# Opening stage of a two-layer diffusion trunk: unread products in idle time, one weight pair loaded ahead of two slabs, and products of two tiles taken weight part by weight part

### Which function is being tuned?

```python
sh1, sc1, g1, sh2, sc2, g2 = split(silu(c) @ ada_w[i] + ada_b[i], 6)    # same for c_ctx
a_lat = h * (1 + sc1) + sh1                  # 512 latent tokens x 1024
a_ctx = hc * (1 + csc1) + csh1               # 256 context tokens x 1024
p = a @ w_in                                 # attention projection, f32
...                                          # attention, norm, ConvFFN, then a layer of gated linear attention
```

### Which lines change?

The load order of the opening becomes ada_w[1], ada_w[0], x of pair 0, ada_w[3], ada_w[2], slab 0, slab 1, x of pair 1, then pairs 2 and 3 (each ada_w[2m+1], ada_w[2m], x). TensorE makes products of ones that nothing reads: five before the spreading, three after it, nine between the first and second shift stage. ScalarE rounds slabs 0 and 1 after the second modulated tile instead of ahead of the first, and VectorE subtracts them after x_lo of the second tile instead of ahead of the first pair's biases. TensorE takes tiles 0 and 1 against w_hi of both slabs first and against w_lo afterwards; the other tiles as before.

```diff
--- before.py
+++ after.py
@@ -410,15 +410,27 @@
                 sp.dma_start(ada_w[slot][:, :, :].rearrange("p a b -> p (a b)"), ada_in[n]).then_inc(ada_in_sem[slot], 16)
 
 
-            for m in range(KT // 2):
-                for j in (2 * m + 1, 2 * m):
-                    sp.dma_start(ada_w[j][:, :, :].rearrange("p a b -> p (a b)"), (first_in[m] if j % 2 == 0 else ada_in[FIRST_PAIRS[j]])).then_inc(
-                        ada_first[j], 16)
-                    if j % 2 == 1:
-                        sp.dma_start(h_res[:, 2 * m:2 * m + 2, :], x_in[:, 2 * m:2 * m + 2, :]).then_inc(x_loaded[m], 16)
-                if m == 0:
-                    slab_load(0, 0)
-                    slab_load(1, 1)
+            def first_load(j):
+
+                source = first_in[j // 2] if j % 2 == 0 else ada_in[FIRST_PAIRS[j]]
+                sp.dma_start(ada_w[j][:, :, :].rearrange("p a b -> p (a b)"), source).then_inc(ada_first[j], 16)
+
+            def x_load(m):
+
+                sp.dma_start(h_res[:, 2 * m:2 * m + 2, :], x_in[:, 2 * m:2 * m + 2, :]).then_inc(x_loaded[m], 16)
+
+            first_load(1)
+            first_load(0)
+            x_load(0)
+            first_load(3)
+            first_load(2)
+            slab_load(0, 0)
+            slab_load(1, 1)
+            x_load(1)
+            for m in (2, 3):
+                first_load(2 * m + 1)
+                first_load(2 * m)
+                x_load(m)
             slab_load(2, 2)
             slab_load(3, 3)
             sp.dma_start(rope[:, :, :], rope_in).then_inc(sem["const_in"], 16)
@@ -570,10 +582,6 @@
                         if n == KT - 1:
                             last.then_inc(sem["slab_done"], 1)
 
-            def modulated(count):
-
-                return [(k, sem["x_ready"], KT * count + k + 1) for k in range(KT)]
-
             def first_modulated(base, c, tokens):
 
                 out_of = (lambda slot: pm[slot ^ base % 2]) if base != S_GLA else (lambda slot: pm[slot])
@@ -638,13 +646,21 @@
                     for _ in range(IDLE_PRODUCTS[tokens]):
                         pe.matmul(pm[1][:, 512:512 + P], eye[:, :], eye[:, :], start=True, stop=True)
 
+            def idle_products(count):
+
+                for _ in range(count):
+                    pe.matmul(pm[3][:, 256:256 + P], ones[:, 0:1].to_broadcast([P, P]), ones[:, 0:1].to_broadcast([P, P]), start=True,
+                              stop=True)
+
             pe.wait_ge(sem["ones_done"], 2)
+            idle_products(5)
             pe.wait_ge(sem["rep_in"], 16)
             for c in range(2):
                 for a in (0, 512):
                     last = pe.matmul(pm[c][:, a:a + 512], ones[0:1, 0:1].to_broadcast([1, P]), cond_rep[0:1, c, a:a + 512],
                                      start=True, stop=True)
                 last.then_inc(sem["rep_spread"], 1)
+            idle_products(3)
             pe.wait_ge(sem["cond_done"], 1)
 
 
@@ -661,14 +677,38 @@
                                          cond[:, k:k + 1, :].to_broadcast([P, P // 2, 2]), start=(k == 0), stop=(k == KT - 1))
                     last.then_inc(sem["ada_done"], 1)
 
-            def first_pairs(k):
-
-                if k % 2 == 0:
-                    for m in ((0, 1) if k == 0 else (k // 2 + 1,)):
-                        if m < KT // 2:
-                            first_shift(m)
-
-            first_slabs(0, x_hi, x_lo, TOK, modulated(0), before=first_pairs)
+            first_shift(0)
+            idle_products(9)
+            first_shift(1)
+
+            def first_product(w, x, slot, k):
+
+                for at, a, b in pieces(TOK):
+                    last = pe.matmul(pm[slot][:, at:at + b - a], w[slot][:, k * P:(k + 1) * P], x[:, k, a:b],
+                                     start=(k == 0 and w is w_hi and x is x_hi), stop=(k == KT - 1 and w is w_lo))
+                return last
+
+            for k in range(2):
+                pe.wait_ge(sem["x_ready"], k + 1)
+                for slot in range(2):
+                    if k == 0:
+                        pe.wait_ge(sem["split_hi"], slot + 1)
+                    first_product(w_hi, x_hi, slot, k)
+                    first_product(w_hi, x_lo, slot, k)
+            for slot in range(2):
+                pe.wait_ge(sem["split_lo"], slot + 1)
+                for k in range(2):
+                    first_product(w_lo, x_hi, slot, k)
+            for k in range(2, KT):
+                if k in (2, 4):
+                    first_shift(k // 2 + 1)
+                pe.wait_ge(sem["x_ready"], k + 1)
+                for slot in range(2):
+                    first_product(w_hi, x_hi, slot, k)
+                    first_product(w_hi, x_lo, slot, k)
+                    last = first_product(w_lo, x_hi, slot, k)
+                    if k == KT - 1:
+                        last.then_inc(sem["slab_done"], 1)
 
             def head_squares(h):
 
@@ -1039,8 +1079,6 @@
             for c in range(2):
                 act.wait_ge(sem["rep_spread"], c + 1)
                 act.activation(cond_rep[:, c, :], pm[c][:, :], ACT.Silu).then_inc(sem["rep_done"], 1)
-            for s in range(2):
-                split(s, s)
 
             def modulate(n, c, tokens):
 
@@ -1078,6 +1116,9 @@
                                           bias=mods[:, 0, SH1 + n, c:c + 1], scale=mods[:, 0, SC1 + n, c:c + 1])
                 last.then_inc(sem["mod_f"], 1)
                 high_part(n, 0, TOK)
+                if n == 1:
+                    for s in range(2):
+                        split(s, s)
 
             def copy_qkv(s, i, u, src):
                 act.activation(tile_for(qkv[:, bass.ds(s, 1), :].rearrange("p a b -> p (a b)")), bank_of(src), ACT.Copy).then_inc(sem["psum_free"], 1)
@@ -1568,7 +1609,7 @@
                     first_scale(m, half)
                     if m > 0:
                         first_low(2 * m - 2 + half)
-                if m == 0:
+                if m == 1:
                     for s in range(2):
                         rest(s, s)
                 for half in range(2):
```

### Where does the old version spend its time?

One profiled execution on the slowest core, in us unless ns is written; L12 is line 12 of the kernel. 1 busy time (PEld: TensorE's weight loads), 2 busy tenths in 40 slices (PEclk: granted clock), 3 DMA queues, 4 the chain that ended last, 5 costly groups with the idle time before them and its releaser, 6 DMA issues.

```text
span 1681.8 us, 23525 instructions
## 1 busy us (share of the span) xinstructions
PE 1628.5 (97%) x8768; PEld 1460.0 (87%) x8768; DVE 1116.2 (66%) x1795; ACT 700.6 (42%) x1087; POOL 109.5 (7%) x94
## 2 busy tenths in 40 slices
PE   7999999999999999999999998999989999999997
PEld 6998777899999999999999986877767788888885
DVE  6688766486888668875785656176775663564466
ACT  4211655336333223332334665255544543343345
POOL 0200000033000000000001400000002100000002
PEclk9999999999999999999999999999999999999998
DMA  9344200041334333443332112100123233333322
GB/s 369 117 153 141 73 1 1 17 140 45 127 124 135 121 132 112 139 137 122 104 99 85 51 50 75 49 26 26 39 69 94 77 98 101 96 92 100 100 87 75
DMA packets 37346, 159.79 MB, mean 95 GB/s; under 512 B 4146, under 2 KB 4402, under 8 KB 31122
## 3 DMA queue, kind: packets, MB, share of 16 engines
q1 hardware_dynamic: 37266, 158.70, 28.8%
HBM read 156.59 MB, written 2.10 MB: 94 GB/s over the span
## 4 chain that ended last, share of the span: by engine, by line
PE 89%; DVE 3%; ACT 3%; issue 2%; DMA 1%; POOL 1%; SPq 0%; ACTq 0%; DVEq 0%; POOLq 0%
PE pm L547 55%; PE pm L529 5%; PE pm L789 4%; PE pm L877 4%; PE pm L971 3%; PE pm L718 3%; PE pm L567 2%; PE pm L744 2%; PE pm L697 2%; PE pm L924 2%; PE pm L731 1%; PE pm L907 1%; DMA ada_w<-first_ada 1%; POOL x_lo L2108 1%; PE pm L659 1%
## 5 line engine op out<-in xcount | busy, mean ns | idle before, releaser
L1490 DVE TENSOR_TENSOR w_lo<-raw,w_hi 128x1024 fp32r<-128x1024 f32 x185 | 230.8, 1250 | 327.0 <-ACT w_hi L1032 283.3
L1032 ACT ACTIVATE w_hi<-raw 128x1024 fp32r<-128x1024 f32 x171 | 181.3, 1060 | 547.8 <-PE pm L547 460.2
L547 PE MATMUL pm<-x_hi,w_hi 128*128 128x384 f32 (+1 forms) x1272 | 372.9, 351 | 6.0 <-DVE w_lo L1490 6.0
L547 PE MATMUL pm<-x_hi,w_lo 128*128 128x384 f32 (+1 forms) x1272 | 372.1, 350 | 0.0
L547 PE MATMUL pm<-x_lo,w_hi 128*128 128x384 f32 (+1 forms) x1272 | 371.9, 350 | 0.0
L547 PEld LDWEIGHTS pm<-x_hi,w_hi 128*128 128x128 f32 x1272 | 232.2, 188 | 21.1 <-DVE w_lo L1490 6.6
L547 PEld LDWEIGHTS pm<-x_hi,w_lo 128*128 128x128 f32 x1272 | 232.5, 188 | 14.2
L547 PEld LDWEIGHTS pm<-x_lo,w_hi 128*128 128x128 f32 x1272 | 232.6, 188 | 14.0
L2126 POOL TENSOR_TENSOR sum<-sum,sq_t 128x768 f32<-128x768 f32 (+1 forms) x28 | 46.8, 1672 | 941.3 <-ACT sq_t L1173 941.3
L1516 DVE CUSTOM_DVE_ANT_0 ada_w<-ada_w,cond_rep 128x1024 f32<-128x1024 f32 x80 | 102.5, 1281 | 0.0
L547 PE MATMUL pm<-hid_hi,w_hi 128*128 128x384 f32 (+1 forms) x330 | 98.7, 353 | 0.3 <-DVE w_lo L1490 0.3
(11 more groups left out here) (261 smaller groups left out, 2771.9 us busy)
## 6 DMA issues: line engine op xcount, KB each, us to landing
raw<-slabs SPq DMA_DIRECT2D x185, 512.0 KB, 3.6
ada_w<-ada SPq DMA_DIRECT2D x44, 1024.0 KB, 4.9
ada_w<-first_ada SPq DMA_DIRECT2D x4, 1024.0 KB, 19.0
raw<-gates SPq DMA_DIRECT2D x8, 512.0 KB, 3.6
h_res<-x SPq DMA_DIRECT2D x4, 768.0 KB, 17.1
out<-h_res SPq DMA_DIRECT2D x8, 256.0 KB, 2.0
rope<-rope SPq DMA_DIRECT2D x1, 512.0 KB, 23.7
level_f<-level SPq DMA_DIRECT2D x1, 448.0 KB, 4.5
```

What stands on the lines that cost most here:

```text
L547: last = pe.matmul(out_p[:, at:at + b - a], w[slot][:, ks], x[:, k, a:b], start=(k == 0 and w is w_hi and x is hi), stop=(k == tiles - 1 a ...
L1032: act.activation(w_hi[nxt % 2][:, :], raw[nxt % 4][:, :], ACT.Copy).then_inc(sem["split_hi"], 1)
L1490: dve.tensor_tensor(w_lo[nxt % 2][:, :], raw[nxt % 4][:, :], w_hi[nxt % 2][:, :].bitcast(FP32), ALU.subtract).then_inc(sem["split_lo"], 1)
```

### How long did it take before?

| quantity | before |
|---|---|
| median of three runs | 1685.47 us |
| the profiled execution's own time | 1684.68 us |
| span of its trace | 1681.8 us |
| TensorE busy, whole span | 1628.5 us (97%) |
| VectorE / ScalarE busy, whole span | 1116.2 / 700.6 us |
| moved by DMA, 13.2 to 22.5 us | 411 to 435 GB/s |
| spreading the conditioning vectors (L645), 8 matmuls | 3.73 to 10.89 us |
| the four shift stages (L659), 32 matmuls each, start and length | 13.21: 5.90; 22.49: 3.84; 30.36: 3.73; 38.09: 3.73 us |
| granted TensorE clock in the opening 54 us | 1.00 in every stretch |
| VectorE in the opening | busy from 11.99 to 26.02 us |
| one subtraction w_lo (L1490) / one rounding w_hi (L1019) | 1.2 / 1.06 us |

### What did the forecast say?

The prediction took the change to act on the first 50 us alone, bound by the tiles on VectorE and ScalarE once the weights land earlier. 1685.47 us less 2.5 us gave 1682.9 us, range 1680.7 to 1685.2.

### Faster or slower?

New time over old: 0.998, so close to no change.

The changed kernel took 1682.51 us (median of 20 runs, 1679.44 to 1683.78), the kernel before 1685.57 us beside it (20 runs, 1683.18 to 1687.79): 3.06 us less, a ratio of 0.998 with an interval of 0.9974 to 0.9986, so 2.4 to 4.4 us of gain. The profiled execution took 1680.13 us with a span of 1678.3 us.

A forecast was written before the change was run, and what follows sets the result against it.

The forecast's parts named there:

- The second pair's weights land 4.2 us earlier: Opening, second shift stage: its weights land about 4.2 us earlier, near 18.2 us, and the stage ends near 22 us.
- The tiles take part of that back: Opening, tiles: VectorE's second-pair biases stay near 25.8 us, only shift-stage waits shrink; x_lo of tile 7 ends near 45.4 us.
- TensorE starts its last tile as soon as that x_lo is there: End of the opening: TensorE can start the last tile at 45.4 us instead of near 47.9 us, 2.5 us gained.
- The bound that the prediction named: Opening: the tiles' pace on VectorE and ScalarE bounds the last tiles, with x_lo of tile 7 near 45.4 us.
- The unread products may speed the spreading: Start of the opening: faster spreading (7.16 us before) releases VectorE earlier; at most 1.3 us more, less than even odds.
- The slower outcome that was named: Opening: late slabs hold ScalarE and VectorE past the second tile; pair 2's biases slip 3 us, time 1686.5 us.
- the 4.8 us forecast: Opening, load queue: the slabs arrive about 4.8 us later under the new load order.

### Why was the prediction right in its time and where its sum was not?

The prediction was 1682.9 us, with 1680.7 to 1685.2 as range, and the measured median is 1682.51 us, 3.06 us below before. The time and the side are right. That the time lies within 0.4 us of the forecast is in part luck: the opening gave 1.86 us of the 2.5 counted on, and the clock, which had no term in the sum, gave the rest. Of its steps:

- The second pair's weights land 4.2 us earlier, near 18.2 us: right. The second shift stage started at 18.57 us instead of 22.49 us, behind the unread products; without those TensorE waited for the weights until 18.01 us.
- The tiles take part of that back, as VectorE does the same work in another order, and only its waits for shift stages shrink: right. The second pair's biases came at 25.68 us (25.81 before), the waits fell from 1.92 to 0.37 us, and the last x_lo ended at 45.00 us against 45.4 forecast.
- TensorE starts its last tile as soon as that x_lo is there, so 2.5 us are gained in the opening: in the changed kernel's trace this term was mis-sized, because a wait was left out. TensorE stood still for 1.52 us, until the third pair's weights landed at 28.39 us, and from there it worked without a gap; it began the last tile at 46.04 us, 1.04 us behind its x_lo, and slab 0 was done at 47.26 us, 1.86 us earlier than in the first trace of the kernel before. The bound that the prediction named lies close behind: in the trace of the changed kernel without its unread products the same weights landed 1 us earlier, at 27.41 us, TensorE began the last tile 0.2 us behind its x_lo, and slab 0 was done at 46.56 us, 2.56 us earlier than before. With slab 1 not loaded (0.5 MB less) the wait was gone, and slab 0, held by the tiles, was done at 47.47 us, in a trace whose VectorE was 1.06 us later.
- The unread products may speed the spreading of the conditioning vectors, for up to 1.3 us: they didn't, it took 7.19 us after and 7.16 before. The changed kernel without any unread product took 3.1 us less than the kernel before, as much as with them.
- The slower outcome that was named, slabs too late for ScalarE and VectorE, didn't occur in the change, because the splits were moved as well: ScalarE rounded both slabs by 23.07 us without delay to the second pair. With the new load order alone the tiles were late, since the slabs' splits stood ahead of the first of them: slab 0 was done at 52.47 us, and the median was 1.15 us above the kernel before, which isn't clear of noise (ratio 1.0003, 0.9994 to 1.0012). In its trace ScalarE began to round slab 0 at 19.48 us instead of 14.36, 5.1 us later, near the 4.8 us forecast; that term takes a pair's weights as 2 MB, which is right, as each of the two loads of a pair is 1 MB (1024 KB in the profile), though the text ahead of the prediction says 1 MB for the pair.
- What the prediction missed, and what makes up the sum in its place: it took the one trace of before for its usual opening. There the second shift stage takes 3.84 us at full clock behind 3.39 us of idle time. In two further traces of the same kernel the stage ran at half clock behind 3.98 and 3.65 us of idle time and took 5.47 and 5.46 us, 1.6 us more; in a trace with this opening and a delay put in behind slab 4 it took 5.31 us. The Trainium skill says in "TensorE: Matmul & The Clock Gate", under "What's actually happening", that the array's clock is halved when it is idle and that the monitor's window doesn't reset when a kernel starts, which is why the transition moves from run to run. The traces agree: the same program shows both forms, 3.84 us and 5.47 us.

The main cause of the measured outcome is then twofold. The new order of loads and splits lets TensorE start the second stage 3.9 us earlier and ends the opening 1.86 us earlier; and the idle time ahead of that stage, which half clock followed in three of four traces of the old opening, is gone. Over all executions the mean granted clock rose from 0.9933 to 0.9943, which is 1.7 us of TensorE's time in 1680 us. The mean of the traced span fell by 2.9 us (1682.9 to 1680.0), so by this account, an estimate, 1.2 us are the schedule's. Executions with the same listed clock, 0.994, agree with it: their mean span is 1682.1 us in 11 of the kernel before and 1680.7 in 15 of the changed one, 1.4 us less. Another 0.4 us lay outside the traced span, where the kernel before spent 2.2 us in the mean and the changed one 1.8 us; no trace shows why.

That closing this idle time counts for itself is shown by fourteen unread products in it and nothing else changed: 1682.92 us against 1686.16 us, ratio 0.9984 (0.9975 to 0.9993), with a mean granted clock of 0.9946 against 0.9932. The load order's share is shown less sharply. With the old order and the rest of the change slab 0 was done at 49.47 instead of 47.26 us, and the gain was 1.37 instead of 3.06 us; but the interval of the one gain (0.2 to 3.2 us) overlaps that of the other (2.4 to 4.4 us).

What stays open: the filled idle time raised the clock by 0.0014, which is worth 2.4 us, where the second stage itself accounts for 1.6 us, and not in every execution. Part of the rise lies late in the kernel: from 970 to 1245 us the granted clock is 0.98 in all three traces of the kernel before and 0.99 with the idle time filled and in the changed kernel. It is 0.99, too, in the trace of the kernel before with a delay behind slab 4, whose mean clock over all executions stayed at 0.9934. Whether the late part comes with the closed idle time or by chance, these traces don't tell. The two parts of the gain aren't separate either, as the earlier load closes most of the same idle time.

### What carries over to other kernels?

Where a difference of a few tenths of a per cent is at stake, read two or three traces of the kernel before ahead of a sum: the mean granted clock of each execution, times the span, tells whether the one trace is a usual one (here 1.7 us per 0.001). An idle time of TensorE ahead of a short, serial stage can cost more than itself: here half clock behind it made a stage of 3.84 us into one of 5.46 us in two of three traces. Filling such a time helped where little of it was left: with fourteen products 0.90 us were left and the stage kept 3.84 us, with nine 2.12 us were left and it took 5.46 us. A load that is moved forward moves the wait to the next load in the queue, so follow the queue one load further than the one that was moved.

### What did the runs show of the hardware?

- The granted clock fell behind short idle times of TensorE, but not by their length alone: in the opening it fell behind 2.12, 2.83, 3.65, 3.98 and 4.84 us, and stayed behind 0.90, 1.21, 1.32, 1.52 and 1.88 us and, in one trace of the kernel before, 3.39 us.
- The spreading kept a slow pace through all of its 7.16 us of unbroken work: 8 matmuls of 512 columns with one row of weights, about 0.85 us from one to the next by their weight loads (5.28, 6.13, 6.99 us in the changed kernel), 1.7 ns a column. The unread products, of 128 columns and all 128 rows, took 0.25 us each ahead of the spreading (2.50 us for ten) and 0.12 us each, 0.9 ns a column, behind the first shift stage (2.17 us for eighteen), so the spreading ran near half clock. Five full products (these ten matmuls) right ahead of it changed nothing (7.19 us), while the shift stage behind it, with all 128 rows, sped up within itself (5.90 us, against 3.73 us at full clock). Whether the single row is the reason no run shows. The profile's granted clock reads 1.00 there all the same, so at the start of a kernel the durations are to be trusted over that column.
- One and the same load landed at 20.51, 21.38 and 22.49 us in three executions of the kernel before: single traces of a stage that waits for a load differ by up to 2 us, where the whole change was worth 3.
